# Moving the sample group's key scores into the prompt tiles of the cross-attention

## What was changed

The first part of the sample attention becomes a generator, `sample_k_phase`: the samples' query projection and the spreading of the query up to its first yield, then one sample's key load and scores per yield. The loop over the prompt blocks takes three steps of it after each block; what is left is run before `attn_sample`, which keeps softmax and value product. The generator has its own buffers in the region of the mixer's output (YT_OFF), and the samples' query projection is no longer made ahead of the last prompt block.

```diff
--- before.py
+++ after.py
@@ -691,8 +691,12 @@
                     b = proj(Wq, fc * 128, ti, c0, w)
                     act(qT[:, fc, 0:w], b[:, 0:w], AF.Identity, [b], [qT], scale=0.0625)
             qproj(tiles[0])
+            stile = [t for t in tiles if t[3] == "s"]
+            kgen = sample_k_phase(layer, stile[0][0], stile[0][1], stile[0][2]) if stile else iter(())
             for tidx, (ti, c0, w, kind, g0) in enumerate(tiles):
                 nxt = tiles[tidx + 1] if tidx + 1 < len(tiles) else None
+                if nxt is not None and nxt[3] == "s":
+                    nxt = None
                 if kind == "p":
                     def stA(sb_):
                         tk = slice(sb_ * 128, (sb_ + 1) * 128)
@@ -737,6 +741,8 @@
                             nxt = None
                         stB(sb_, bq_[sb_])
                         stC(sb_)
+                        for _ in range(3):
+                            next(kgen, None)
                     for h in range(4):
                         for dc in range(2):
                             e_ = 2 * h + dc
@@ -744,28 +750,32 @@
                             mm(b[:, 0:w], [(Vp[layer][:, mc, e_ * 128:(e_ + 1) * 128], PT[:, 2 * h + mc, 0:w]) for mc in range(2)], [Vp[layer], PT], [b])
                             act(oT[:, e_, 0:w], b[:, 0:w], AF.Copy, [b], [oT])
                 else:
-                    attn_sample(layer, qT, oT)
+                    for _ in kgen:
+                        pass
+                    attn_sample(layer, oT)
                 for oc in range(8):
                     b = nb()
                     mm(b[:, 0:w], [(Wo[:, kc, oc * 128:(oc + 1) * 128], oT[:, kc, 0:w]) for kc in range(8)], [Wo, oT], [b])
                     add_to_x(ti, c0, w, oc, b)
 
-        def attn_sample(layer, qT, oT):
-            A0 = T0 + 2048
-            KV = [av(A0 + i * 1024, [128, 2, D], BF16) for i in range(3)]
-            q_tm = av(A0 + 3072, [NS, D], BF16)
-            junk = av(A0 + 3584, [128, 256], F32)
-            STs = av(T0 + 6144, [128, 2, NS, 4], F32)
-            S_sm = av(T0 + 6144 + 128, [64, 256], F32)
-            PTs = av(T0 + 6144 + 384, [128, 2, NS, 4], F32)
-            Pm = av(T0 + 6144 + 512, [128, 2, 4, NS, NS], BF16)
-            sm = av(T0 + 7680, [128, 16], F32)
+        def sample_k_phase(layer, ti, c0, w):
+            Y0 = YT_OFF
+            Kr = [av(Y0 + i * 1024, [128, 2, D], BF16) for i in range(3)]
+            q_tm = av(Y0 + 3072, [NS, D], BF16)
+            junk = av(Y0 + 3584, [128, 256], F32)
+            STs = av(Y0 + 3840, [128, 2, NS, 4], F32)
+            qTs = av(Y0 + 3968, [128, 8, NS], BF16)
+            Wq = wview(slots[0], 1024)
+            for fc in range(8):
+                b = proj(Wq, fc * 128, ti, c0, w)
+                act(qTs[:, fc, :], b[:, 0:w], AF.Identity, [b], [qTs], scale=0.0625)
             bq = nb()
             for fc in range(8):
-                tr(bf(bq)[0:NS, fc * 128:(fc + 1) * 128], qT[:, fc, 0:NS], ident_b[:], [qT, ident_b], [bq])
+                tr(bf(bq)[0:NS, fc * 128:(fc + 1) * 128], qTs[:, fc, :], ident_b[:], [qTs, ident_b], [bq])
             act(q_tm[:, :], bf(bq)[0:NS, :], AF.Copy, [bq], [q_tm])
+            yield
             for n in range(NS):
-                Kb = KV[n % 3]
+                Kb = Kr[n % 3]
                 P.dma("pool", Kb[:], ck[layer, n].rearrange("(c p) f -> p c f", p=128), writes=[Kb])
                 qb = [nb(), nb()]
                 for i in range(2):
@@ -774,6 +784,17 @@
                     for h in range(4):
                         stt(junk[:, :], Kb[:, mc, h * 256:(h + 1) * 256], 1.0, qb[h // 2][:, (h % 2) * 256:(h % 2) * 256 + 256], ALU.mult, ALU.mult,
                             [Kb, qb[h // 2]], [junk, STs], accum_out=STs[:, mc, n, h:h + 1])
+                yield
+
+        def attn_sample(layer, oT):
+            A0 = T0 + 2048
+            KV = [av(A0 + i * 1024, [128, 2, D], BF16) for i in range(3)]
+            q_tm = av(A0 + 3072, [NS, D], BF16)
+            STs = av(YT_OFF + 3840, [128, 2, NS, 4], F32)
+            S_sm = av(T0 + 6144 + 128, [64, 256], F32)
+            PTs = av(T0 + 6144 + 384, [128, 2, NS, 4], F32)
+            Pm = av(T0 + 6144 + 512, [128, 2, 4, NS, NS], BF16)
+            sm = av(T0 + 7680, [128, 16], F32)
             bS = nb()
             for mc in range(2):
                 tr(bS[0:64, mc * 128:(mc + 1) * 128], STs[:, mc, :, :].rearrange("p n h -> p (n h)"), ident_f[:], [STs, ident_f], [bS])
```

## What the kernel has to compute

```python
def _cross_attn(h, k, v, wq, wo):
    n, t, _ = h.shape
    q = (h @ wq).reshape(n, t, X_HEADS, X_HEAD_DIM)
    s = jnp.einsum('nthd,nmhd->nhtm', q, k).astype(jnp.float32) * (X_HEAD_DIM ** -0.5)
    a = jax.nn.softmax(s, axis=-1).astype(v.dtype)
    o = jnp.einsum('nhtm,nmhd->nthd', a, v).reshape(n, t, D_MODEL)
    return o @ wo
...
        x = x + _cross_attn(h, mem_k[layer], mem_v[layer], W['wq_x'][layer], W['wo_x'][layer])
```

## The kernel as it stood

| | |
|---|---|
| time, median of 2 runs | 3317.61 us (3316.45 to 3318.78) |
| profiled execution's own time | 3346.95 us |
| its span (slowest core, core 7) | 3345.3 us |
| spans of the 8 cores | 3290.3 to 3345.3 us |
| TensorE (PE) busy | 2217.7 us, 66% |
| VectorE (DVE) busy | 1138.0 us, 34% |
| ScalarE (ACT) busy | 665.1 us, 20% |
| chain that ended last | PE 57%, DVE 16%, DMA 10%, ACT 8%, issue 7% |

### Its profile

One profiled execution on the slowest core, in us unless ns is written; L12 is line 12 of the kernel. 1 busy time (PEld: TensorE's weight loads), 2 busy tenths in 40 slices (PEclk: granted clock), 3 DMA queues, 4 the chain that ended last, 5 costly groups with the idle time before them and its releaser, 6 DMA issues.

```text
span 3345.3 us, 33833 instructions; the slowest of 8 cores (3290.3 to 3345.3 us)
## 1 busy us (share of the span) xinstructions
PE 2217.7 (66%) x11122; PEld 1025.7 (31%) x11122; DVE 1138.0 (34%) x2860; ACT 665.1 (20%) x1191; POOL 162.7 (5%) x226
## 2 busy tenths in 40 slices
PE   3375476899676589956553463269985866137995
PEld 2232132344233234433211231134432433013443
DVE  0043532222444232224454426322233532723222
ACT  1122233201112320132221430021111133002012
POOL 1000000000000000000000001110000000110000
PEclk9677778789788799977776675569986877558997
DMA  4900114532213345330002106477220131658411
GB/s 86 189 14 1 26 26 63 82 51 39 38 26 51 51 64 81 51 107 20 1 0 61 27 1 101 73 116 108 39 38 7 24 51 17 104 87 123 68 14 52
DMA packets 112878, 181.92 MB, mean 54 GB/s; under 512 B 5947, under 2 KB 55827, under 8 KB 112675
## 3 DMA queue, kind: packets, MB, share of 16 engines
q0 software_dynamic: 103120, 153.24, 30.3%
q1 hardware_dynamic: 9587, 26.53, 2.3%
HBM read 319.83 MB, written 14.58 MB: 100 GB/s over the span
## 4 chain that ended last, share of the span: by engine, by line
PE 57%; DVE 16%; DMA 10%; ACT 8%; issue 7%; DVEq 1%; POOL 0%; ACTq 0%; SPq 0%; POOLq 0%
PE pb L324 52%; ACT arena L344 7%; DVE arena L356 5%; DVE arena L351 3%; DVE arena L347 3%; DVE slot L351 3%; PE pb L341 2%; DMA arena<-cv 2%; PE pb L333 2%; DMA arena<-w_up 2%; DMA arena<-x_p 1%; DMA slot<-wk_x 1%; DVEq L172 1%; PE pb L338 1%; DMA slot<-wq_x 1%
## 5 line engine op out<-in xcount | busy, mean ns | idle before, releaser
L324 PE MATMUL pb<-hT,arena 128*128 128x512 bf16 (+1 forms) x3520 | 658.2, 348 | 25.9 <-DMA arena<-w_gate 10.4
L324 PE MATMUL pb<-arena,slot 128*128 128x512 bf16 (+2 forms) x3168 | 581.1, 343 | 59.3 <-DMA slot<-wk_x 26.1
L344 ACT ACTIVATE arena<-pb 128x512 f32<-128x512 f32 (+10 forms) x599 | 322.4, 540 | 1474.3 <-PE pb L324 882.7
L324 PEld LDWEIGHTS pb<-hT,arena 128*128 128x128 bf16 x3520 | 300.5, 99 | 383.4 <-issue 102.8
L347 DVE TENSOR_TENSOR xT<-xT,pb 128x512 f32<-128x512 f32 (+1 forms) x320 | 185.6, 584 | 589.0 <-PE pb L324 585.3
L324 PEld LDWEIGHTS pb<-arena,slot 128*128 128x128 bf16 x3168 | 272.0, 100 | 369.2 <-issue 106.0
L324 PE MATMUL pb<-hT,slot 128*128 128x512 bf16 (+1 forms) x1792 | 343.3, 351 | 17.7 <-DMA slot<-wq_x 13.1
L347 DVE TENSOR_TENSOR arena<-arena,pb 128x512 bf16<-128x512 f32 (+2 forms) x276 | 163.1, 591 | 562.2 <-PE pb L324 526.7
L356 DVE SCALAR_TENSOR_TENSOR hT<-xT,prm,arena 128x512 bf16<-128x512 f32 (+1 forms) x240 | 155.4, 648 | 192.1 <-ACT arena L344 169.6
L324 PEld LDWEIGHTS pb<-hT,slot 128*128 128x128 bf16 x1792 | 154.7, 103 | 203.2 <-issue 54.3
L341 PE MATMUL pb<-ident_f,arena 128*128 128x128 f32 (+6 forms) x354 | 75.5, 389 | 210.9 <-DVE arena L356 75.4
(11 more groups left out here) (108 smaller groups left out, 1228.1 us busy)
## 6 DMA issues: line engine op xcount, KB each, us to landing
arena<-w_gate POOLq DMA_DIRECT2D x20, 1024.0 KB, 12.2
arena<-w_up POOLq DMA_DIRECT2D x20, 1024.0 KB, 17.2
arena<-ck POOLq DMA_DIRECT2D x32, 512.0 KB, 5.6
arena<-cv POOLq DMA_DIRECT2D x32, 512.0 KB, 7.6
slot<-w_down POOLq DMA_DIRECT2D x8, 1536.0 KB, 20.5
slot<-w_down POOLq DMA_DIRECT2D x8, 1280.0 KB, 28.0
arena<-x_p SPq DMA_DIRECT2D x16, 512.0 KB
slot<-wq_x POOLq DMA_DIRECT2D x16, 512.0 KB, 9.9
```

Source lines behind the costliest of these rows:

```text
L324: inst = e.matmul(out_ap, lhsT=l, rhs=r, start=(i == 0), stop=(i == n - 1))
L344: P.op("act", lambda e: e.activation(out=out, in_=in_, func=func, **kw), reads, writes)
```

## On the chip

Run time went down by 0.55%.

| | before | after |
|---|---|---|
| ratio of the times | 1 | 0.9945 (95% interval 0.9926 to 0.9964) |
| median of all runs | 3328.72 us (34 runs) | 3300.52 us (35 runs) |
| profiled execution: slowest core's span | 3345.3 us | 3295.4 us |
| first prompt maximum to sample softmax, layer 0, 8 cores | 194.2 to 195.3 us | 185.1 to 186.9 us |
| the same, layer 1 | 194.2 to 195.1 us | 185.0 to 186.7 us |

A forecast was written before the change was run, and what follows sets the result against it. VectorE was taken to set the pace of the sample score phase. Per layer, 75 us removed, 67 back and about 5 more in projections left about 3 us of gain, about 6 in all: 3311 us, range 3282 to 3345.

The forecast's parts named there:

- VectorE's idle pieces cannot be filled, since the next block's maximum stands behind 24 products: Prompt softmax loop: VectorE's queue is in order, so 10 samples stand in the open, costing 44 us per layer.
- Each of the two overlaps hides about half of its 13.2 us, because TensorE must wait for score banks: Under the next tile's projection and the value product behind block 3: each place still costs 6.5 us per layer.
- The removed and returned sums: Per layer: 75 us removed from the end of the attention, 67 us back in the prompt loop.
- the separate 5 us for a lower TensorE clock in the thinned blocks: Thinned prompt loop: a lower TensorE clock may cost about 5 us more in projections.
- The way to the other side: Prompt projections: TensorE's clock stays at half level, doubling 15 us stretches, time 3345 us; slower given 0.08.

## Afterwards

### Why the prediction was right, and which of its terms was off

The forecast was 3311 us, 0.2% below before, in a range of 3282 to 3345; the ratio came out at 0.9945. Direction and range held, and the gain was about three times the small one forecast: 18 us, not 6.

**What set the outcome.** The 16 samples' key products are VectorE work, and the change hides them only where TensorE has a long run of its own beside them. In each layer 76.5 us leave the end of the attention and 68.2 us come back in the blocks. Per layer some 12 us of the 70.6 us of products are hidden: 7.9 us under the second tile's projection and 3.9 us beside the first tile's value product; 3.5 us of that are spent again, because the new waits and the moved query phase cost more than those that they replace. The main cause that so little was gained is the four open blocks, which have no such run: 10 of the 16 samples stand there, and for their 44.1 us of products, the query phase and the waits the blocks grew by 53.5 us. With all samples put back behind the tiles, the change's buffers kept, the stretch was 194.5 to 195.8 us, as before (194.2 to 195.3; with the change 185.0 to 186.9). With all of them in the blocks that have no such run it was 198.7 to 199.8 us, slower than without any interleaving. With eight at each of the two places it was 181.1 to 182.4 us, and each place hid about what it had hidden with three samples (8.7 and 4.0 us).

**"VectorE's idle pieces cannot be filled, since the next block's maximum stands behind 24 products": right, and worth 17 us a layer.** An open block with three samples grew from 7.0 to 21.1 us, by 14.1 us for 13.2 us of products. With the next block's maximum recorded ahead of the products, and nothing else altered, the block took 16.8 us and the stretch 168.3 to 169.6 us. So the order accounts for 4.3 of the 14.1 us. The other 9.8 us are not a matter of order: in a block of before VectorE waited only 3.3 us for the exponentials, and with the maximum ahead it had no wait over 0.34 us left. The Trainium skill gives the rule in "PSUM — Partial Sum Buffer", section "Engine vs sequencer instructions": the queues of ScalarE and VectorE are strict first in, first out. The trace agrees: the maximum started at 1919.60 us, behind the last product, with its scores there since 1911.95 us.

**"Each of the two overlaps hides about half of its 13.2 us, because TensorE must wait for score banks": the sum nearly right, the halves uneven, the reason right in the main at one place.** The two cost 5.4 and 9.3 us more than before, forecast 6.5 each. Beside the value product the waits for banks are in the trace, two of them 2.33 us each. Under the projection TensorE waits once, 1.29 us; the rest of the 5.4 us is its own work, 2.73 us of products that spread the query rows and a projection 1.27 us longer, while VectorE is done 8.88 us early.

**The removed and returned sums: right.** Forecast were 75 us removed and 67 back; measured on one core 76.5 and 68.2. The query phase and its extra wait cost 6.9 us, the other open blocks 0.8 to 0.9 us of first wait each.

**The step that failed is the separate 5 us for a lower TensorE clock in the thinned blocks.** No row stood behind its size. In the blocks themselves the clock hardly had room to fall: on core 7 in layer 0 it was 0.50 before and after. Behind them it was lower than before, 0.83 and 0.88 instead of 0.90 and 1.00, and the two projections took 16.79 and 15.90 us instead of 15.52 and 13.97. But that is 3.2 us, not 5, and it is contained in the 5.4 and 9.3 us of the two overlaps: their sum, 14.7 us, is only 1.7 us above the 13 us charged for them. To add 5 us more counted the same time again. Without it the forecast would have been 8 us a layer; 8.6 and 9.4 us were measured. The net is a small difference of two sums near 70 us, so an error of 5 us in one term changed it by more than half.

**The way to the other side did not come.** It had the clock at half level through the whole of the prompt projections, doubling 15 us stretches. The projection had a granted clock of 0.83 and grew by 1.3 us.

What stays open is the whole kernel's time with all samples at the two places: the stretch fell by another 4 us a layer, but the ratio to before, 0.9976 (0.9932 to 1.0021), does not show it.

### What to carry to other kernels

Work moved into a loop on an engine that is "half idle" fills the idle time only if the loop's next dependent instruction does not queue behind it: ask for every moved piece which instruction of the old chain stands next in that engine's order, and record that one first. Then compare amounts: 3.3 us of waiting in a block cannot take 13.2 us of products in any order. The other free time is a long run of another engine with nothing of this engine's in between; it too is limited, here to 7.9 and 3.9 us with three samples and 8.7 and 4.0 with eight. When removed and returned time nearly cancel, check that no cost is charged both as a term of its own and inside a stretch.

### What was not expected of the hardware

On core 7 in layer 0, thinning the loop did not lower TensorE's clock in it, since that had been at 0.50 already, and the runs behind it lost little: 64 products took 13.97 us at a granted clock of 1.00, 15.52 us at 0.90 behind the blocks of before, and 16.79 us at 0.83 behind an open block of after. And the cores of one execution are far apart before they reach the edited code: up to 37.8 us (1862.3 to 1900.1 us at the first maximum of layer 0 in the profiled execution before), more than twice the gain; the stretch from that maximum to the sample softmax differed over the cores by only some 1 us before and under 2 us after.
